# Where the MoE tokens come from: TensorE transposes and ScalarE copies in place of GpSimd and VectorE, and two gathers ahead of the first expert piece

## The diff under test

GpSimd no longer multiplies `rows` by the LN1 gain, VectorE no longer adds the shift, and the two broadcast loads of gain and shift (1024 KB each) are gone. In their place TensorE transposes `h_t` back, four blocks of 128 x 128 to a PSUM bank, and ScalarE copies each bank into `tokens` with the columns reordered: four banks for the first 128 tokens, then, through the same banks, four for the rest. The first bank's transposes stand ahead of those of the logits, the others behind them; ScalarE's copies of the second half stand behind the router's Exp. A one-element Sqrt stands ahead of ScalarE's wait for LN1's moments. The rank products get a semaphore of their own, apart from the counts. The second quarter of the first gather is moved ahead of the first expert piece, and the third and fourth behind the first and second piece.

```diff
--- before.py
+++ after.py
@@ -182,8 +182,6 @@
         h_t = turned[:, :].rearrange("p (k t) -> p k t", k=KD)
         mix_t = region[:, :].rearrange("p (k t) -> p k t", k=KD)
         total = region[:, :].rearrange("p (t d) -> p t d", t=TT)
-        gain1 = region[:, 0:D]
-        shift1 = region[:, D:2 * D]
         gain2 = ring[:, LAST_SLOT, 0:D]
         shift2 = ring[:, LAST_SLOT, D:2 * D]
 
@@ -243,7 +241,7 @@
         x_here = [sem(f"x_here{t}") for t in range(TT)]
         params_here = sem("params_here")
         gates_here = sem("gates_here")
-        gain_here = [sem(f"gain_here{i}") for i in range(3)]
+        gain_here = sem("gain_here")
         chunk_here = [sem(f"chunk_here{s}") for s in range(RAW)]
         arrived = [sem(f"arrived{s}") for s in range(RING)]
         consts = sem("consts")
@@ -294,7 +292,7 @@
         lru_done = sem("lru_done")
         state_ready = sem("state_ready")
         out_taken = sem("out_taken")
-        h2_gained = sem("h2_gained")
+        h2_back = sem("h2_back")
         h2_ready = sem("h2_ready")
         h2_turned = sem("h2_turned")
         h2t_act = sem("h2t_act")
@@ -304,6 +302,7 @@
         exps_ready = sem("exps_ready")
         masks_ready = sem("masks_ready")
         ranks_ready = sem("ranks_ready")
+        counts_ready = sem("counts_ready")
         items_ready = sem("items_ready")
         order_ready = sem("order_ready")
         pick_ready = sem("pick_ready")
@@ -499,8 +498,8 @@
                     load(s, j, expert)
 
             sp.wait_ge(piece_used, (PIECES - 1) * (EXPERTS - 1))
-            sp.dma_start(gain2, io["ln2_g"][0].partition_broadcast(P)).then_inc(gain_here[2], 16)
-            sp.dma_start(shift2, io["ln2_b"][0].partition_broadcast(P)).then_inc(gain_here[2], 16)
+            sp.dma_start(gain2, io["ln2_g"][0].partition_broadcast(P)).then_inc(gain_here, 16)
+            sp.dma_start(shift2, io["ln2_b"][0].partition_broadcast(P)).then_inc(gain_here, 16)
             sp.wait_ge(items_ready, 1)
             n_items = sp.value_load(items[0:1, 0, 0:1], min_val=0, max_val=ITEMS)
             with sp.If(n_items > 0):
@@ -562,21 +561,9 @@
 
             for j in range(2 * (len(IN_ORDER) + OUT_CHUNKS)):
                 lower_w(j)
-                if j == 2 * len(IN_ORDER) + 3:
-
-                    pool.wait_ge(mix_lo, 2)
-                    pool.dma_start(gain1, io["ln1_g"][0].partition_broadcast(P)).then_inc(gain_here[1], 16)
-                    pool.dma_start(shift1, io["ln1_b"][0].partition_broadcast(P)).then_inc(gain_here[1], 16)
-
-
-            pool.wait_ge(gain_here[1], 32)
-            for t in range(TT):
-
-                pool.wait_ge(norm_ready, t + 1)
-                pool.wait_ge(h2_turned, 4 * (t + 1))
-                nc.gpsimd.tensor_tensor(rows[:, t, :], rows[:, t, :], gain1, ALU.mult).then_inc(h2_gained, 1)
-
-            pool.wait_ge(h2_ready, TT)
+
+
+            pool.wait_ge(h2_ready, 4 * TT)
             pool.wait_ge(pick_w_ready, 1)
             for t in range(TT):
                 ins = nc.gpsimd.tensor_scalar(out=by_piece_row(total[:, t]), in0=by_piece_step(tokens[:, t]), scalar1=ALPHA, scalar2=0.0,
@@ -584,7 +571,7 @@
             ins.then_inc(total_ready, 1)
 
             rest = total[:, TT - 1, VEC_COLS:]
-            pool.wait_ge(gain_here[2], 32)
+            pool.wait_ge(gain_here, 32)
 
             pool.wait_ge(last_scaled, 1)
             nc.gpsimd.tensor_tensor(rest, rest, gain2[:, VEC_COLS:], ALU.mult).then_inc(pool_gained, 1)
@@ -765,6 +752,8 @@
 
 
             act.wait_ge(norm_p_ready, 1)
+
+            nc.scalar.activation(rt[:, 500:501], eps[:, :], ACT.Sqrt)
             for t in range(TT):
                 act.wait_ge(var_ready, TT + t + 1)
                 nc.scalar.activation(rstd[:, t:t + 1], moments[:, t, 1:2], ACT.Sqrt, bias=eps[:, 0:1]).then_inc(root_ready, 1)
@@ -775,8 +764,17 @@
                 ins = nc.scalar.copy(router_t[at, :], psum[at, t, 0:P])
             ins.then_inc(logits_copied, 1)
 
+            def take_tokens(t):
+
+                for q in range(QUARTERS):
+                    act.wait_ge(h2_back, t * QUARTERS + q + 1)
+                    nc.scalar.copy(tokens[:, t, q * 512:(q + 1) * 512].rearrange("p (k m) -> p k m", k=KP),
+                                   psum[:, 4 + q, :].rearrange("p (m k) -> p k m", k=KP)).then_inc(h2_ready, 1)
+
+            take_tokens(0)
             act.wait_ge(exps_in, 1)
             nc.scalar.activation(rt[:, 480:490], rt[:, 470:480], ACT.Exp).then_inc(exps_ready, 1)
+            take_tokens(1)
 
 
             nc.scalar.activation(sig[:, 0:1], eps[:, :], ACT.Silu)
@@ -1118,10 +1116,6 @@
                 link(V.tensor_tensor(dst, cand[:, :, 0:n], wide(first, n), ALU.is_equal))
 
 
-            dve.wait_ge(gain_here[1], 32)
-            for t in range(TT):
-                dve.wait_ge(h2_gained, t + 1)
-                V.tensor_tensor(by_piece_step(tokens[:, t]), by_piece_row(rows[:, t]), by_piece_row(shift1), ALU.add).then_inc(h2_ready, 1)
             dve.wait_ge(gates_here, 16 * 8)
             dve.wait_ge(logits_ready, 1)
             link(V.tensor_tensor(logits, psum[:, 2:2 + TT, 0:GROUPS + EXPERTS],
@@ -1203,6 +1197,7 @@
             dve.wait_ge(vec, steps[0])
             columns = unit_columns(0)
             pick_hots(columns, UNITS[0][0], slot_id[:, 0:UNITS[0][0]]).then_inc(pick_ready, 1)
+            dve.wait_ge(counts_ready, 1)
             link(V.tensor_copy(count, psum[0:1, 3, 0:EXPERTS]))
             place_hots(columns[0], UNITS[0][0], slot_id[:, 0:UNITS[0][0]]).then_inc(pick_w_ready, 1)
 
@@ -1212,7 +1207,6 @@
 
             pairs = room[:, 0:RANKED * RANKED].rearrange("p (a b) -> p a b", a=RANKED)
             key = key[:, 0:RANKED]
-            dve.wait_ge(h2_ready, TT)
             link(V.scalar_tensor_tensor(out=key, in0=count[:, FIXED:], scalar=64.0, in1=number[0:1, FIXED:], op0=ALU.mult, op1=ALU.subtract))
             link(V.tensor_tensor(pairs, square_of(key, 1), square_of(key, 2), ALU.is_gt))
             link(V.tensor_reduce(out=pos, in_=pairs, axis=AX.X, op=ALU.add))
@@ -1315,7 +1309,7 @@
             dve.wait_ge(stats_seen, 1)
             for t in range(TT):
                 aggregate(t, 4)
-            dve.wait_ge(gain_here[2], 32)
+            dve.wait_ge(gain_here, 32)
 
             dve.wait_ge(root_ready, 3 * TT)
             V.reciprocal(rstd[:, :], rstd[:, :]).then_inc(rstd_ready, 1)
@@ -1486,18 +1480,31 @@
                 for t in range(TT):
                     ins = mm(psum[t * SLOTS:t * SLOTS + n, t, 0:P], router_w[:, k, :], h_t[:, k, t * P:(t + 1) * P], k == 0, k == KD - 1)
             ins.then_inc(logits_t, 1)
+
+            def turn_back(t, q):
+
+                for k in range(4):
+                    ins = nc.tensor.transpose(psum[:, 4 + q, k * P:(k + 1) * P], h_t[:, 4 * q + k, t * P:(t + 1) * P], ident[:, :])
+                ins.then_inc(h2_back, 1)
+
+            turn_back(0, 0)
             pe.wait_ge(logits_copied, 1)
             for t in range(TT):
                 at = slice(t * SLOTS, t * SLOTS + n)
                 ins = nc.tensor.transpose(psum[:, 2 + t, 0:n], router_t[at, :], ident[at, at])
             ins.then_inc(logits_ready, 1)
+            for q in range(1, QUARTERS):
+                turn_back(0, q)
+            for q in range(QUARTERS):
+                pe.wait_ge(h2_ready, q + 1)
+                turn_back(1, q)
 
             pe.wait_ge(masks_ready, 1)
             mm(psum[:, 0, 0:EXPERTS], before[:, :], mask[:, 0], True, True)
             mm(psum[:, 0, EXPERTS:2 * EXPERTS], before[:, :], mask[:, 1], True, False)
-            mm(psum[:, 0, EXPERTS:2 * EXPERTS], ones[:, :], mask[:, 0], False, True)
+            mm(psum[:, 0, EXPERTS:2 * EXPERTS], ones[:, :], mask[:, 0], False, True).then_inc(ranks_ready, 1)
             mm(psum[:, 3, 0:EXPERTS], ones[:, :], mask[:, 0], True, False)
-            mm(psum[:, 3, 0:EXPERTS], ones[:, :], mask[:, 1], False, True).then_inc(ranks_ready, 1)
+            mm(psum[:, 3, 0:EXPERTS], ones[:, :], mask[:, 1], False, True).then_inc(counts_ready, 1)
 
             def gather(u, q):
 
@@ -1505,7 +1512,7 @@
                     pe.wait_ge(pick_ready, u + 1)
                 if u == 0:
 
-                    pe.wait_ge(h2_ready, TT)
+                    pe.wait_ge(h2_ready, 4 * TT)
                 else:
 
                     pe.wait_ge(xg_copied, u * QUARTERS + q)
@@ -1583,6 +1590,7 @@
 
                 if x == 0:
                     gather(0, 0)
+                    gather(0, 1)
                 elif lane == 0:
 
                     pe.wait_ge(xg_copied, (u + 1) * QUARTERS)
@@ -1593,8 +1601,7 @@
                         pe.wait_ge(xg_copied, q + 1)
                     gate_up(s, q, lane, slots, gu_out(x, slots)).then_inc(piece_used, 1)
                     if x == 0 and q < 2:
-                        for later in ((1, 2), (3,))[q]:
-                            gather(0, later)
+                        gather(0, q + 2)
```

## The program it belongs to

```python
def reference(x, ln_in_g, ..., ln2_g, ln2_b):
    h = layer_norm(x, ln_in_g, ln_in_b)                      # x: (1, 256, 2048), float32
    for l in range(DEPTH):                                   # DEPTH = 1
        z = jnp.einsum("btd,dc->btc", h, w_in[l])            # 2048 -> 4096
        ...
        a_out = gelu(lru_g) * rg_lru(causal_depthwise_conv(lru_x, ...), ...)
        b_out = silu(layer_norm(causal_depthwise_conv(conf_v * sigmoid(conf_g), ...), ...))
        mix = jnp.einsum("btc,cd->btd", jnp.concatenate([a_out, b_out], axis=-1), w_out[l])
        h = layer_norm(DN_ALPHA * h + mix, ln1_g[l], ln1_b[l])
        ffn = hier_moe(h, ...)
        h = layer_norm(DN_ALPHA * h + ffn, ln2_g[l], ln2_b[l])
    return h

def hier_moe(x, wg, bg, we, be, w_gate, w_up, w_down):
    # softmax over 4 groups, the best group; in it the best 2 of 8 experts, softmax of the two
    ...
    for g in range(N_GROUPS):                                # 32 experts of 2048 -> 512 -> 2048
        h = silu(einsum("btd,edf->btef", x, w_gate[g])) * einsum("btd,edf->btef", x, w_up[g])
        y = y + einsum("btef,efd->btd", h * w_full[:, :, g, :, None], w_down[g])
    return y
```

## The kernel as it stood

| | before |
|---|---|
| time, median of 3 runs | 1357.12 us (1355.16 to 1359.82) |
| profiled execution, its own time | 1354.49 us |
| span in the profile | 1352.7 us |
| mean granted TensorE clock | 0.925 |
| PE busy | 1078.6 us (80%) |
| DVE busy | 485.0 us (36%) |
| POOL busy | 263.0 us (19%) |
| ACT busy | 249.9 us (18%) |
| DMA moved | 463.76 MB, mean 343 GB/s |

### Profiler output for the unedited kernel

How to read it: one execution, slowest core, us unless ns; L and a number is a source line. 1 busy time by engine, 2 the same in 40 slices (tenths; PEclk the granted TensorE clock), 3 DMA queues, 4 the chain that set the end, 5 groups by cost and what they waited for, 6 DMA issues and landing times.

```text
span 1352.7 us, 19779 instructions
## 1 busy us (share of the span) xinstructions
PE 1078.6 (80%) x8460; PEld 645.1 (48%) x8460; DVE 485.0 (36%) x929; ACT 249.9 (18%) x357; POOL 263.0 (19%) x84
## 2 busy tenths in 40 slices
PE   8999988599589977998698866766599958896561
PEld 5999988599543423453243422422245324242120
DVE  6695797611752221113333111222110311222116
ACT  2444456533311100010010100100001001010001
POOL 5877854667420000000000000000000000000002
PEclk9999989899879989999899987988899989998876
DMA  7555533488539999999999999999999999999992
GB/s 217 187 187 187 162 109 122 146 285 318 230 145 414 411 420 421 421 421 421 420 421 422 421 421 420 421 421 421 421 421 419 414 421 421 421 422 420 421 410 92
DMA packets 107111, 463.76 MB, mean 343 GB/s; under 512 B 6953, under 2 KB 56521, under 8 KB 56969
## 3 DMA queue, kind: packets, MB, share of 16 engines
q1 hardware_dynamic: 105840, 459.30, 84.8%
q0 software_dynamic: 672, 2.94, 0.7%
q10 hardware_dynamic: 507, 0.21, 0.1%
HBM read 460.32 MB, written 2.10 MB: 342 GB/s over the span
## 4 chain that ended last, share of the span: by engine, by line
PE 39%; SPq 30%; DMA 15%; DVE 10%; ACT 3%; issue 3%; DVEq 0%; ACTq 0%
PE psum L1336 38%; SPq L437 20%; SPq L442 10%; DMA ring<-in_exp_w_down 8%; DMA ring<-in_exp_w_up 6%; DVE psum L953 2%; DVE region L1197 1%; DVE scratch L996 1%; ACT w_hi L630 1%; DVE scaling L1124 1%; DVE scratch L994 1%; DVE scratch L1037 1%; ACT turned L788 1%; SPq L468 0%; DVE region L1329 0%
## 5 line engine op out<-in xcount | busy, mean ns | idle before, releaser
L1336 PE MATMUL psum<-ring,turned 128*32 128x256 f32 (+2 forms) x3584 | 364.8, 458 | 122.2 <-DMA ring<-in_exp_w_up 115.2
L1197 DVE TENSOR_TENSOR region<-region,psum 128x512 f32<-128x512 f32 x256 | 160.2, 682 | 533.7 <-PE psum L1336 533.7
L1336 PEld LDWEIGHTS psum<-ring,turned 128*32 128x32 f32 (+2 forms) x3584 | 150.6, 126 | 334.8 <-DMA ring<-in_exp_w_up 165.3
L561 POOL TENSOR_TENSOR w_lo<-w_raw,w_hi 128x2048 fp32r<-128x2048 f32 x48 | 224.2, 4675 | 103.3 <-ACT w_hi L630 103.2
L1336 PE MATMUL psum<-ring,rows 128*32 128x512 f32 (+2 forms) x1024 | 183.1, 683 | 50.5 <-DMA ring<-in_exp_w_down 46.6
L590 POOL TENSOR_TENSOR region<-region,ring 128x1152 f32<-128x1152 f32 x1 | 3.2, 3197 | 949.1 <-ACT region L851 949.1
L1336 PEld LDWEIGHTS psum<-ring,rows 128*32 128x32 f32 (+2 forms) x1024 | 49.0, 128 | 152.6 <-issue 98.9
L630 ACT CAST w_hi<-w_raw 128x2048 fp32r<-128x2048 f32 x48 | 91.3, 1904 | 151.1 <-PE psum L1336 149.1
L1336 PE MATMUL psum<-rows,turned 32*128 32x512 f32 (+2 forms) x512 | 99.7, 645 | 0.8 <-ACT rows L814 0.8
L1336 PEld LDWEIGHTS psum<-turned,scaling 128*128 128x128 f32 x704 | 84.0, 195 | 31.3 <-issue 22.9
L953 DVE SCALAR_TENSOR_TENSOR psum<-scratch,psum 128x256 f32<-128x256 f32 x248 | 97.9, 485 | 0.0
(11 more groups left out here) (200 smaller groups left out, 712.2 us busy)
## 6 DMA issues: line engine op xcount, KB each, us to landing
ring<-in_exp_w_gate SPq DMA_DIRECT2D x128, 1024.0 KB, 24.7
ring<-in_exp_w_up SPq DMA_DIRECT2D x128, 1024.0 KB, 26.9
ring<-in_exp_w_down SPq DMA_DIRECT2D x128, 1024.0 KB, 25.8
w_raw<-in_w_in SPq DMA_DIRECT2D x16, 2048.0 KB, 9.0
w_raw<-in_w_out SPq DMA_DIRECT2D x8, 2048.0 KB, 8.8
rows<-in_x SPq DMA_DIRECT2D x2, 1024.0 KB, 6.3
region<-in_ln_g POOLq DMA_DIRECT2D x1, 1024.0 KB, 8.6
region<-in_ln_b POOLq DMA_DIRECT2D x1, 1024.0 KB, 11.0
```

Of the source, the lines that this page charges most:

```text
L561: nc.gpsimd.tensor_tensor(split_part(w_lo, j), raw_part(j), split_part(w_hi, j), ALU.subtract).then_inc(w_lo_ready, 1)
L1197: V.tensor_tensor(dst, dst, psum[:, bank, :], ALU.add).then_inc(added, 1)
L1336: return nc.tensor.matmul(dst, lhs, rhs, start=first, stop=last)
```

## Measured

The edit saved 0.72% of the run time.

| | before | changed |
|---|---|---|
| time, median of 6 runs | 1356.17 us (1354.13 to 1361.76) | 1345.75 us (1343.91 to 1350.66) |
| ratio to before, 95% interval | | 0.9928 [0.9909, 0.9948] |
| profiled execution, its own time | 1354.49 us | 1350.66 us |
| span in the profile | 1352.7 us | 1348.8 us |
| mean granted TensorE clock | 0.925 | 0.918 |

The account below looks back on a forecast made before the run. The weight stream, waiting on the first expert pieces' use, sets the end: 8.1 + 1.2 + 4.8 = 14.1 us, less 1.2 at the first piece and something for new waits, about 13; from 1357.1 to 1344.3 us, range 1340.5 to 1349.5.

Parts of the forecast that it names:

- That the first use of the expert pieces sets the end: Weight stream, stopped by eight full ring slots: the end should move by as much as the first expert pieces are used earlier.
- VectorE's passes: Between logits in PSUM (362.24 us) and the router: VectorE building the tokens until 370.39 us is removed, 8.1 us.
- The Sqrt table: Ahead of the first normalisation: loading the table early removes 1.28 us, called 1.2.
- The clock: TensorE behind the router: mostly full clock instead of 0.50, worth 4.8 us over gather, first piece and mask products.
- the first piece's 1.9 us: First expert piece on TensorE: 1.9 us saved at mostly full clock; it took 5.57 us against 3.65 for a later one.
- the 1 us for the mask products: Mask products on TensorE: about 1 us saved, one of them shortened by the split of the semaphore.
- The gather's 1.9 us: First gather on TensorE: about 1.9 us saved at mostly full clock, half of 3.78 us, an estimate.
- The forecast's other case: TensorE's clock stays lower until some 8 us of work have passed: sum 8 to 10 us, time about 1348 us.
- The stated range: Whole kernel: 1340.5 to 1349.5 us, with chances of 0.93 faster, 0.05 within 0.3%, 0.02 slower.
- The 1.2 us for the second gather: Second gather ahead of the first piece: costs 1.2 us on that piece only, repaid by the second piece.
- The forecast's way to no gain: Slow strided PSUM copies hold mask products in TensorE's in-order queue, later expert units swallow the rest: about 1356 us.

## Afterwards

### Why the prediction was nearly right

The forecast was 1344.3 us, 13 us under the 1357.1 us of the three runs then known; measured were 1345.75 us beside 1356.17 us, 10.4 us less. The main cause of the measured gain is that VectorE no longer builds the tokens ahead of the router's first step, while the stream of expert weights stands still: with that work alone left out of the old kernel it took 1349.05 us beside 1356.32 us, 7.3 us less. Times below are counted from the mixer's end, VectorE's step that takes in the last chunk of the output projection, and the third slot is the third ring slot loaded anew, 11.74 us earlier in the changed kernel.

**That the first use of the expert pieces sets the end.** This was the forecast's base, and it held in kind. The stream is dry until the first piece is used, then runs at about 420 GB/s to the end. Over eight kernels, the two and six variants, the third slot was loaded anew between 41.9 and 55.7 us after the mixer's end, and the span ended between 995.1 and 1005.9 us after it, in nearly the same order.

**VectorE's passes: 8.1 us were forecast, and about 7.5 us measured.** In the old kernel the router's first step started 8 us after its logits lay in PSUM. With VectorE's two token passes alone left out, it started 7.5 us earlier, some 0.5 us behind the logits, a delay that the forecast didn't count. The third slot came back 7.1 us earlier. From the other side, with the old work of GpSimd and VectorE put as dead work beside the new and everything else of the change kept, the kernel took 1350.97 us beside the changed kernel's 1345.75 us; the router started 5.8 us and the third slot came 6.3 us later. With two such passes on VectorE only they came 4.0 and 3.6 us later, and it took 1348.68 us. In both directions the third slot moves nearly as far as the router's start.

**The Sqrt table: 1.2 us were forecast, 1.33 us measured on the logits.** Without the early Sqrt the logits came 1.33 us later. At the third slot only 0.66 us of it was left, and nothing that the times resolve.

**The clock: this term of the sum was too large.** The forecast took mostly the full clock for the mask products, the gather and the first piece, 4.8 us. The router's start was 8.85 us earlier and the third slot 11.74 us, so 2.9 us came from everything behind the router's start: the clock, the split semaphore and the gather order. Of the three parts of the term, the first piece's 1.9 us came (3.65 us in place of 5.57 us). Of the 1 us for the mask products 0.47 us came, from the masks to the start of the first gather. The gather's 1.9 us did not come at all. The clock was at 1.00 when the mask products started; but TensorE had waited 2.65 us for the masks and then waited 1.32 us more, the clock was at 0.50 between 374 and 378 us, and the two gathers took 5.87 us. With dead transposes in those waits the clock stayed at 1.00, the gathers took 3.84 us, and the third slot came 2.0 us earlier still, at 41.9 us: 13.8 us ahead of the old kernel, about where the forecast had the second and third pieces. So the missing 2 us at that point are the clock's. The forecast's other case, a clock that stays low and a time of about 1348 us, came true for the gathers and not for the first piece. The stated range held both cases, so the time alone doesn't tell them apart.

**The sum itself.** 14.1 less 1.2 is 12.9, before anything for new waits, and 13 us off 1357.1 us is 1344.1 us, not 1344.3 us. The 1.2 us for the second gather belonged to the first piece only, by the forecast's own words, and not into a sum for the end. These slips are small, but the number came nearer than its terms: they gave 13 to 14 us, the third slot moved by 11.74 us and the end of the profiled span by 8.87 us. The medians show 10.4 us, which fits a profiled execution of the old kernel that was 1.7 us faster than its median.

**Passing the gain on to the end: a loss that the sum lacked.** Of 11.74 us at the third slot, 8.87 us were left at the end of the profiled span, and of 13.8 us with TensorE kept busy 10.8 us. Part is lost in the stream. Where the expert units keep TensorE all but fully busy, around 1030 to 1060 us, the stream of the changed kernel fell to 375 GB/s in one stretch of 10 us, and that of the old kernel to 397 GB/s; over the 30 us this costs some 1.5 us against 0.7 us, an estimate from the rates and 421 GB/s. The last down piece started 10.2 us earlier, counted from the mixer's end. The rest is lost behind the last transfer, where TensorE works partly at the lower clock:

The old kernel's last two groups on TensorE, then the changed kernel's:

```profile
1320.26 1.93 PE L1336 MATMUL psum<-ring,rows 128*32 128x512 f32 x16 [1.06 <-DMA ring<-in_exp_w_down]
...
1322.98 2.00 PE L1336 MATMUL psum<-rows,turned 32*128 32x512 f32 x16 [0.80 <-ACT rows L814]
```

```profile
1314.99 3.31 PE L1330 MATMUL psum<-ring,rows 128*32 128x512 f32 x16 [2.74 <-DMA ring<-in_exp_w_down]
1319.10 2.00 PE L1330 MATMUL psum<-rows,turned 32*128 32x512 f32 x16 [0.81 <-ACT rows L812]
```

The last down piece took 3.31 us in place of 1.93 us, and from its start to the end of the span it was 33.8 us in place of 32.4 us. The eight profiles fall into two groups. In the three kernels whose third slot came at 48.6 us or later TensorE waited 1.1 to 1.3 us for the last down piece, which took 1.92 to 1.93 us. In the five with the third slot at 47.6 us or earlier it waited 2.7 to 3.9 us, and the piece took 2.86 to 3.64 us; in three of these five the last scatter took 3.80 us too, where it takes 2.00 us at the full clock. With TensorE kept busy ahead of the first gathers 2.7 us were lost there. So the loss goes with the early third slot; why the last wait is longer then, no run tested, and it stays open.

**What was feared came in small part.** The forecast's way to no gain was slow copies that hold up TensorE, and later units that swallow the rest. ScalarE's strided copies out of PSUM took 0.52 to 0.59 us each, ended 2.3 us ahead of the gather, and no mask product waited behind them. The later units took under 1 us. The gather order was counted at 1.2 us on the first piece and nothing later: with the old order put back the first slot came back 1.3 us earlier and the third 0.5 us later, and the time was 1345.35 us.

### What to carry to other kernels

When a transfer stream stands still because its ring is full, the chain up to the first use of a piece counts for the end for the most part, however small its steps (here three quarters of it or more in each profile); work that only a later consumer needs belongs on an engine that idles in that chain, not in the queue of the engine that carries it. Count the chain at the clock that TensorE will have after its waits, not at the clock of a busy stretch: waits of 2.65 and 1.32 us among short products stood here ahead of gathers of 5.87 us that took 3.84 us with the waits filled. And follow events from a common point behind unrelated parts of the kernel: the two profiled spans are only 3.9 us apart and would have hidden most of a gain of 10 us.

### What the runs showed that was not expected

The mixer of the changed kernel's profile ended 4.97 us later than that of before, though nothing in it is slower by the change. It comes from one collision of VectorE with GpSimd. GpSimd and VectorE of the old kernel around 200 us, then of the changed one:

```profile
194.58 14.62 POOL L561 TENSOR_TENSOR w_lo<-w_raw,w_hi 128x2048 fp32r<-128x2048 f32 x3 [3.59 <-ACT w_hi L630]
...
199.14 0.69 DVE L987 SCALAR_TENSOR_TENSOR scratch<-scratch 128x512 f32<-128x512 f32 x1
199.75 5.08 DVE L988 TENSOR_TENSOR scratch<-scratch 128x512 f32<-128x512 f32 x1
```

```profile
193.17 14.06 POOL L560 TENSOR_TENSOR w_lo<-w_raw,w_hi 128x2048 fp32r<-128x2048 f32 x3 [3.63 <-ACT w_hi L617]
...
197.87 5.00 DVE L985 SCALAR_TENSOR_TENSOR scratch<-scratch 128x512 f32<-128x512 f32 x1
202.79 4.99 DVE L986 TENSOR_TENSOR scratch<-scratch 128x512 f32<-128x512 f32 x1
```

The same operation takes 0.69 us or 5.00 us. GpSimd runs three subtractions of some 4.7 us without a pause there. What differs is which engine starts first when the second of them is due: in the old kernel VectorE's operation started at 199.14 us and the subtraction at 199.18 us; in the changed kernel the subtraction started at 197.76 us, VectorE's operation at 197.87 us, and it ended only behind the subtraction. TensorE then idled 7.61 us for VectorE's result, began its next products 2.95 us later than in the old kernel, and took 3.78 us for them in place of 1.99 us: its clock fell to a mean of 0.57 between 208 and 216 us. In the profiles of all six experiments VectorE's operation started no later than the subtraction, by up to 0.2 us, and took 0.69 to 0.80 us, and the mixer ended at 346.8 to 348.2 us. So it is a matter of some tenths of a microsecond of timing; that it also makes the scatter of some 5 us between executions of one kernel fits, but wasn't shown. The Trainium skill ("SBUF — State Buffer", section "SBUF: two separate sides") says of the port pair that VectorE and GpSimd share that it is "an **exclusive lock**, not a bandwidth split", held by whoever starts first for the whole instruction, for VectorE's operations with two SBUF inputs among others, these only against a GpSimd operation that reads SBUF. These rows, whose subtractions read SBUF, agree with it: 0.69 us where VectorE started first, 5.00 us where a subtraction of some 4.7 us did.
